# Attention work ordered by due time, the even head's values copied by ScalarE, and the gate matmuls' operand read in memory order

### What is the reference?

```python
def attend(q, k, v, scale): ...          # softmax(q k^T * scale) v
o_diff = diff_attention(dq, dk, dv, p, lam_init)   # o1 - lam * o2, RMS-normed
o_gqa = attend(gq, gk, gv, GQA_HEAD_DIM ** -0.5).reshape(b, t, -1)
o_mla = attend(mq, mk, mv, (MLA_NOPE + MLA_ROPE) ** -0.5).reshape(b, t, -1)
...
g = jax.nn.gelu(y.reshape(b, t, SSM_WIDTH))        # y: output of the SSM scans
z = g @ p['ssm_w_glu'].astype(F32)
out = z[..., :SSM_WIDTH] * jax.nn.sigmoid(z[..., SSM_WIDTH:])
mixed = jnp.concatenate([o_diff, o_gqa, o_ssm, o_mla], axis=-1).astype(h.dtype)
```

### Which lines change?

It has three parts. (1) The matmuls of values are told apart into the even head's (`pve`) and the odd head's (`pvo`), and the even one signals by itself at a unit's end. VectorE's `ce` keeps only the transposition; the copy of the even head's values becomes `ke` on ScalarE. The next holder of the even bank waits for both.

```diff
-    def pe_pv(l, i):
+    def pe_pv(l, i, e):
         u, k = STEPS[i]
         g, h, _ = UNITS[u]
         for w in sPE.new((a_ex, (l, i))):
             pe.wait_ge(*w)
-        at = 0
         nk = 12 if g < 2 else 2
         parts = keys_of(u, k)
         for j, (_, vt, qc) in enumerate(parts):
             n = qc.stop - qc.start
-            for e in range(2):
-                if k == 0 and j == 0:
-                    for w in sPE.new(*hold[obank(u, e)]):
-                        pe.wait_ge(*w)
-                ins = pe.matmul(bank(obank(u, e))[:, qc], lhsT=V4[:, vt, h["v"], 64 * e:64 * e + 128], rhs=pT[i % 3][:, at:at + n],
-                                start=(k == 0 and j == 0), stop=(g == 2 and j == 1) or (g < 2 and k == nk - 1),
-                                skip_group_check=True)
-                at += n
-        ins.then_inc(*pe_pv_c.mark((l, i)))
+            at = (2 * j + e) * n
+            if k == 0 and j == 0:
+                for w in sPE.new(*hold[obank(u, e)]):
+                    pe.wait_ge(*w)
+            ins = pe.matmul(bank(obank(u, e))[:, qc], lhsT=V4[:, vt, h["v"], 64 * e:64 * e + 128], rhs=pT[i % 3][:, at:at + n],
+                            start=(k == 0 and j == 0), stop=(g == 2 and j == 1) or (g < 2 and k == nk - 1),
+                            skip_group_check=True)
+        if e:
+            ins.then_inc(*pe_pv_c.mark((l, i)))
         if k == nk - 1:
-            for e in range(2):
-                hold[obank(u, e)] = [(v_un, (l, u, e))]
+            if e == 0:
+                ins.then_inc(*pe_even.mark((l, i)))
+            hold[obank(u, e)] = [(v_un, (l, u, e))] + ([(a_un, (l, u))] if e == 0 else [])
...
+        if name == "ke":
+
+            for w in sACT.new((pe_even, (l, LAST[u])), *([(g_un, (l, u - 2))] if u >= 2 else []),
+                              *([(v_un, (l, "dif", u - 2))] if u >= 2 and UNITS[u - 2][2][0] == "d" and UNITS[u - 2][2][2] else [])):
+                act.wait_ge(*w)
+            act.copy(Ob[u % 2][0:64, :], bank(obank(u, 0))[0:64, :]).then_inc(*a_un.mark((l, u)))
+            return
...
-            for w in sDVE.new((pe_pv_c, (l, LAST[u])), *([(g_un, (l, u - 2))] if u >= 2 else []),
+            for w in sDVE.new((pe_even if i == 0 else pe_pv_c, (l, LAST[u])), *([(g_un, (l, u - 2))] if u >= 2 else []),
                               *([(v_un, (l, "dif", u - 2))] if u >= 2 and UNITS[u - 2][2][0] == "d" and UNITS[u - 2][2][2] else [])):
                 dve.wait_ge(*w)
             b = bank(obank(u, i))
             here, there = slice(64 * i, 64 * i + 64), slice(64 - 64 * i, 128 - 64 * i)
             if u in ON_ACT:
-                dve.tensor_copy(Db[u % 2][here, :], b[there, :])
+                ins = dve.tensor_copy(Db[u % 2][here, :], b[there, :])
             else:
 
-                dve.transpose(out=Db[u % 2][there, :], in_=b[there, :])
-            dve.tensor_copy(Ob[u % 2][here, :], b[here, :]).then_inc(*v_un.mark((l, u, i)))
+                ins = dve.transpose(out=Db[u % 2][there, :], in_=b[there, :])
+            if i:
+                ins = dve.tensor_copy(Ob[u % 2][here, :], b[here, :])
+            ins.then_inc(*v_un.mark((l, u, i)))
...
+            for w in sPOOL.new((a_un, (l, u)), (a_ax, (l, "rae", u)) if u in ON_ACT else (v_un, (l, "rt", u)),
```

```diff
-                                rhs=ygT[:, kc, :, 64 * g:64 * g + 64].rearrange("p s k -> p k s"), start=(kc == 0), stop=(kc == 1))
+                                rhs=ygT[:, kc, :, 64 * g:64 * g + 64], start=(kc == 0), stop=(kc == 1))
...
-            dve.tensor_scalar(glu_t[f], bank(7), -42.0, None, op0=MAX).then_inc(*v_ax.mark((l, "z2c", f, g)))
+            dve.tensor_scalar(glu_t[f].rearrange("p (k s) -> p k s", s=8), bank(7).rearrange("p (s k) -> p k s", s=8), -42.0, None, op0=MAX).then_inc(*v_ax.mark((l, "z2c", f, g)))
...
-            tt(Ht[:, 4 + f, g * 512:(g + 1) * 512], bank(7), glu_t[f], MUL).then_inc(*v_ax.mark((l, "zout", f, g)))
+            by_token = lambda t: t.rearrange("p (k s) -> p k s", s=8)
+            tt(by_token(Ht[:, 4 + f, g * 512:(g + 1) * 512]), bank(7).rearrange("p (s k) -> p k s", s=8), by_token(glu_t[f]), MUL).then_inc(
+                *v_ax.mark((l, "zout", f, g)))
```

```diff
+    score=("pe", 0.59, 0.435), pve=("pe", 0.37, 0.218), pvo=("pe", 0.37, 0.218), S=("pe", 0.49, 0.33), y=("pe", 0.58, 0.41),
+    dsum=("pe", 0.38, 0.22), z2=("pe", 0.59, 0.44), z1=("pe", 0.59, 0.44), ada=("pe", 0.34, 0.2),
+    exp=("act", 1.02, 0.93), ral=("act", 0.63, 0.53), rae=("act", 0.63, 0.53), drl=("act", 0.7, 0.6), dre=("act", 0.64, 0.54),
+    ye=("act", 0.52, 0.42), yl=("act", 0.61, 0.51), yx=("act", 0.52, 0.42), ze=("act", 0.63, 0.53), zl=("act", 0.72, 0.62),
+    zx=("act", 0.63, 0.53),
...
+def attention_orders(ada, stage=215.0, step=1.05, first=40.0, urgent=3.0):
...
+            latest[y] = min([by] + [latest[z] - lag for z, lag in feeds[y]]) - KIND[y[0]][1]
+        return latest[x]
+
+    rank = {x: start_by(x) - (first if x[0] in ("ce", "co", "ke", "rr", "rt", "un", "dif", "dsq", "dsum", "drl", "dre", "dout") else 0.0)
+            for x in work}
+    left = {e: sorted((x for x in work if engine[x] == e), key=lambda x: rank[x]) for e in ("pe", "act", "dve", "pool")}
...
-            pick = min(can, key=lambda x: (work[x][3], x[1], x)) if can else None
+            can = [x for x in left[e] if start_of(x) <= now + 1e-9 and (e != "pe" or bank_free(x) <= now + 1e-9)]
+            pick = can[0] if can else None
+            if e == "dve" and pick and pick[0] not in ("ce", "co") and exps:
+
+                i = next((i for i in sorted(LAST.values()) if ("pve", i) not in landed), None)
+                if i is not None:
+                    due = landed[("exp", i)] + 0.6 if ("exp", i) in landed else now + (i - begun + 1.0) * step
+                    if due > now - 0.3 and now + KIND[pick[0]][2] > due + 0.5:
+                        can = [x for x in can if now + KIND[x[0]][2] <= due + 0.5]
+                        pick = can[0] if can else None
...
-                ok = start_of(stream[0]) <= now
-                turn = stream[0][0] != "pv" and not aside[e]
-                if ok and not (pick and turn):
+                t = start_of(stream[0])
+                slack = rank[pick] + behind - now if pick else 0.0
+                if t <= now + 1e-9:
+                    if not pick or (e == "act" and owed > 0.0 and slack > urgent):
+                        pick = stream[0]
+                elif pick and e == "act" and t < never and t - now < KIND[pick[0]][2] - 0.1 and owed > 0.9 and slack > urgent:
                     pick = None
```

More of the change, by code:

```diff
@@ L207, in attention_work, with put @@
+SIGNAL, TILE_LANDS, PARAMS_LAND, YG_LANDS = 0.15, 4.6, 8.0, 20.0
+FREES = dict(S="T", y="ys", dsum="drl", z2="z2c", z1="zout", ada="adac")
+ODD_LATER = False
 def attention_work(ada):
     work = {}
-    def put(name, engine, length, after, rank):
-        work[name] = (engine, length, after, rank)
+    def put(name, *after):
+        work[name] = list(after)
     for u, (g, _, dst) in enumerate(UNITS):
[L215 to L223, removed]
-        else:
[L225 to L241, removed]
@@ L242, in attention_work @@
-    for gp in range(8):
-        old = [("HP", gp - 1, 0), ("HP", gp - 1, 1), ("yg", gp - 1), ("scan", gp - 1, 1), ("y", gp - 1, 1)] if gp else []
-        put(("dec", gp), "dve", 0.65, old[3:4], 2)
-        for d in range(2):
[L246 to L291, removed]
+        old = [("un", u - 2)] if u >= 2 else []
@@ new lines, in attention_work @@
+        if u >= 2 and UNITS[u - 2][2][0] == "d" and UNITS[u - 2][2][2] == 1:
+            old += [("dif", u - 2)]
+        put(("ce", u), ("pve", LAST[u]), *old)
+        put(("co", u), ("ce", u), ("pvo", LAST[u]))
+        put(("ke", u), ("pve", LAST[u]), *old)
+        end = "rae" if u in ON_ACT else "rt"
+        put(("ral" if u in ON_ACT else "rr", u), ("co", u))
+        put((end, u), ("ral" if u in ON_ACT else "rr", u))
+        first, same, before = pair_of(u) if dst[0] == "d" else (None, None, None)
@@ new lines, in attention_work @@
+        if dst[0] == "m" or dst[2] == 0:
+            put(("un", u), (end, u), ("ke", u), *([("dout", same)] if same is not None else []))
+            continue
+        put(("un", u), (end, u), ("ke", u), ("un", first))
+        put(("dif", u), ("un", u))
+        put(("dsq", u), ("dif", u), *([("dsum", before)] if before is not None else []))
+        put(("dsum", u), ("dsq", u), *([("dout", before)] if before is not None else []))
+        put(("drl", u), ("dsum", u))
+        put(("dre", u), ("drl", u))
@@ new lines, in attention_work @@
+        put(("dout", u), ("dre", u))
+    for gp in range(8):
+        put(("dec", gp), *([("scan", gp - 1, 1)] if gp else []))
+        for d in range(2):
+            put(("S", gp, d), ("prm", gp), *([("HP", gp - 1, d)] if gp else []))
+            put(("T", gp, d), ("S", gp, d))
+            put(("W", gp, d), ("T", gp, d))
```

(150 more changed lines are left out.)

7 lines of the change are left out of this document (6 added, 1 removed).

### What does the profiler show before the change?

One profiled execution on the slowest core, in us unless ns is written; L12 is line 12 of the kernel. 1 busy time (PEld: TensorE's weight loads), 2 busy tenths in 40 slices (PEclk: granted clock), 3 DMA queues, 4 the chain that ended last, 5 costly groups with the idle time before them and its releaser, 6 DMA issues.

```text
span 1893.6 us, 25568 instructions; the slowest of 8 cores (1871.5 to 1893.6 us)
## 1 busy us (share of the span) xinstructions
PE 1581.4 (84%) x7766; PEld 709.8 (37%) x7766; DVE 1072.0 (57%) x1965; ACT 880.9 (47%) x1263; POOL 510.4 (27%) x658
## 2 busy tenths in 40 slices
PE   1657668777897999998998777787798999999995
PEld 0333224343333344444443323343332444444442
DVE  6663576987443666565335256698745473242334
ACT  3634558877782432111124366687788340302123
POOL 4244604766221002222310320277621000000000
PEclk9888789999998999999999888899999999999997
DMA  9753705443549052323332840434332702323203
GB/s 181 220 145 103 95 7 109 89 95 57 105 92 185 19 112 45 67 62 73 69 87 106 181 87 5 110 82 89 64 74 67 160 3 45 67 38 74 45 1 134
DMA packets 95140, 163.14 MB, mean 86 GB/s; under 512 B 36784, under 2 KB 55856, under 8 KB 89248
## 3 DMA queue, kind: packets, MB, share of 16 engines
q0 software_dynamic: 37616, 76.11, 25.6%
q1 hardware_dynamic: 57392, 85.40, 14.2%
HBM read 195.55 MB, written 42.01 MB: 125 GB/s over the span
## 4 chain that ended last, share of the span: by engine, by line
PE 56%; DVE 18%; issue 9%; POOL 6%; DMA 5%; ACT 5%; SPq 0%; DVEq 0%; ACTq 0%; POOLq 0%
PE pp L1954 17%; PE pp L1930 16%; PE pp L1498 5%; PE pp L1519 5%; PE pp L1908 3%; DVE Qr L827 2%; PE pp L1245 2%; PE pp L1607 2%; DVE Xr L1708 2%; DVE Xr L1645 2%; PE pp L643 1%; DMA Ur<-wada 1%; DVE Xr L1629 1%; ACT Nr L637 1%; DMA ndk<-Xr 1%
## 5 line engine op out<-in xcount | busy, mean ns | idle before, releaser
L1532 ACT ACTIVATE Xr<-pp 128x1024 bf16<-128x1024 f32 x416 | 411.2, 1024 | 121.3 <-PE pp L1498 116.3
L1930 PE MATMUL pp<-Hr,Vr 128*128 128x512 bf16 x1536 | 341.0, 382 | 0.0
L1954 PE MATMUL pp<-Kr,Vr 128*128 128x512 bf16 x1536 | 338.0, 382 | 0.0
L1940 ACT ACTIVATE Vr<-pp 128x512 bf16<-128x512 f32 x192 | 114.5, 598 | 441.9 <-PE pp L1930 429.4
L1519 PE MATMUL pp<-Xr,Vr 128*128 128x512 bf16 (+1 forms) x896 | 258.8, 370 | 46.3 <-DVE Xr L1645 46.3
L1498 PE MATMUL pp<-Qr,Kr 128*128 128x512 bf16 (+1 forms) x896 | 254.5, 372 | 31.1 <-DVE Qr L1411 15.8
L1963 DVE SCALAR_TENSOR_TENSOR Xr<-pp,mod_sb,Xr 128x512 f32<-128x512 f32 x192 | 143.2, 750 | 160.6 <-PE pp L1954 159.4
L1930 PEld LDWEIGHTS pp<-Hr,Vr 128*128 128x128 bf16 x1536 | 150.9, 99 | 182.6 <-issue 5.9
L1954 PEld LDWEIGHTS pp<-Kr,Vr 128*128 128x128 bf16 x1536 | 150.9, 98 | 182.3 <-issue 4.6
L1946 DVE TENSOR_TENSOR Kr<-Vr 128x512 bf16<-128x512 bf16 x192 | 90.1, 477 | 192.7 <-ACT Vr L1940 192.6
L1245 PE MATMUL pp<-Hr,Xr 128*128 128x512 bf16 x480 | 135.0, 435 | 23.2 <-DVE Xr L1371 10.8
(11 more groups left out here) (215 smaller groups left out, 2018.7 us busy)
## 6 DMA issues: line engine op xcount, KB each, us to landing
Vr<-w POOLq DMA_DIRECT2D x32, 1024.0 KB, 10.7
Ur<-wada POOLq DMA_DIRECT2D x80, 256.0 KB, 4.3
Xr<-xT SPq DMA_DIRECT2D x4, 2048.0 KB, 15.2
Xr<-prm_dr SPq DMA_DIRECT2D x16, 512.0 KB, 3.9
Xr<-tab_dr SPq DMA_DIRECT2D x16, 384.0 KB, 4.5
xpark<-Xr SPq DMA_DIRECT2D x3, 2048.0 KB, 6.5
yT<-Xr SPq DMA_DIRECT2D x3, 2048.0 KB, 6.3
Xr<-win POOLq DMA_DIRECT2D x20, 256.0 KB, 6.7
```

The lines of the kernel that those rows point to most:

```text
L1532: act.activation(out=pT[i % 3], in_=PP[i % 2][:, :], func=AF.Exp, scale=UNITS[u][1]["sc"]).then_inc(*a_ex.mark((l, i)))
L1930: ins = pe.matmul(bank(b), lhsT=W1V[n % 4][:, c, m0:m0 + 128], rhs=Ht[:, c, g * 512:(g + 1) * 512], start=(c == 0), stop=(c == 7))
L1940: act.activation(out=rl[n % 4], in_=bank(PBANK["w1", l, q, g, j]), func=AF.Relu).then_inc(*a_rl.mark((l, q, g, j)))
L1954: ins = pe.matmul(bank(b), lhsT=W2V[2 + j // 4][:, j % 4, f * 128:(f + 1) * 128], rhs=aT[:, j, g * 512:(g + 1) * 512], start=(j == 0), sto ...
```

### What were the times without the change?

| what | before |
|---|---|
| time, median of 3 | 1894.13 us (1891.64 to 2068.94) |
| the profiled execution: its time, its span | 1894.65 us, 1893.6 us |
| spans of the eight cores | 1871.5 to 1893.6 us |
| mean granted TensorE clock, core 7 | 0.942 |

### Did it help?

Run time went down by 1.8%.

| what | before | after |
|---|---|---|
| time, median of 4 | 1895.99 us | 1861.23 us (1859.55 to 1861.38) |
| ratio, 95% interval | | 0.9818 [0.9804, 0.9831] |
| the profiled execution: its time, its span | 1894.65, 1893.6 us | 1861.38, 1859.8 us |
| spans of the eight cores, their median | 1871.5 to 1893.6, 1887.7 us | 1832.1 to 1859.8, 1849.5 us |

The kernel became 1.8% faster, 34.8 us. That lies inside the range forecast, 6 us above the forecast, and counts as within 2%.

The account below looks back on a forecast made before the run. The prediction took the attention stages to be bound by a ring of TensorE and ScalarE, neither full, with TensorE held. It summed 1894 - 65 (TensorE time) + 26 (ScalarE copies) = 1855 us, range 1828 to 1887 us.

Parts of the forecast that it names:

- TensorE's holds: Attention stages: in-order TensorE waits for bank copies and runs slow gate matmuls, delaying scores; removing both saves about 65 us.
- the fuller engine: Attention stages: ScalarE, given 48 copies (26 us), becomes fuller than TensorE as its idle time before exponentials, 121.3 us, shrinks.
- the ring: Attention stages: TensorE and ScalarE wait on each other, neither full; exponentials wait for scores, 121.3 us idle over both layers.
- The gate matmuls, 31 us forecast: Both layers' 48 gate matmuls, 1030 ns each, fall from 45 to about 14 us with the operand in memory order.
- The bank wait, 33 to 40 us forecast: Value matmuls wait 46.3 us for VectorE's copy out of the bank; 33 to 40 us of it should go.
- 26 us for the copies: Added cost on ScalarE in the attention stages: 48 copies at 0.55 us each, 26 us.
- For the new order alone I count nothing.: Order of the attention stages' tasks: it may save some stalls or make others, so nothing was counted.
- The way to the other side, late side tasks: Late SSM and gate, or side tasks before exponentials, add 25 us ScalarE stalls per stage: about 1935 us; over 2% slower, 0.08.

### Why the prediction held, and where its steps were off

**The main cause of the 34.8 us.** It is the gate matmuls, which fell from 1030 to 379 ns once they read their operand in memory order. The rest came from the copy on ScalarE and the new order, whose shares depend on each other and on the gate matmuls. The measured times (us):

| order | neither | copy on ScalarE | operand in memory order | both |
|---|---|---|---|---|
| by the old rule | 1896 | 1894.9 | 1877.8 | 1867.5 |
| by the new rule | not run | 1882.7 | 1883.7 | 1861.2 |

Reading the operand in memory order took 18 us off alone, 27 us with the copy already on ScalarE under the old rule, and 21 us in the new order. The copy took off 1 us under the old rule with the strided operand (ratio to the kernel before 1.0005 [0.9988, 1.0023]), 10 us under the old rule with the operand in memory order, and 22 us in the new order. The new order took off 12 us with the copy and the strided operand (ratios 1.0005 and 0.9937 [0.9915, 0.996], intervals apart) and 6 us with both parts, which is less than the intervals; without the copy the kernel in the new order was 6 us slower, also less than the intervals. So the copy gained where the gate matmuls were out of the way, and most in an order made for it. Two limits remain. The two middle kernels of the lower row keep the order that was made for all three parts, so 21 and 22 us are prices in that order. And the medians carry a few us of noise: by the ratio (0.988 [0.9822, 0.9938]) the operand alone is worth 23 us, and the stages say 22.7 us.

**TensorE's holds set the pace.** The forecast said that each exponential waits for scores, which come late because TensorE, in order, is held by value matmuls that wait for a bank and by slow gate matmuls. With both holds shortened, the idle time ahead of the exponentials fell from 121.3 to 68.1 us, and ScalarE's busy share from the first to the last exponential of layer 1 rose from 81 to 92% (slowest core of each), so it became the fuller engine, as forecast. It held in part for the gate matmuls: with the strided operand put back into the changed kernel that idle time was 66.7 us, no more than before, and 14 of the 23 us by which the stages grew lay behind the last exponential, outside the ring.

**The gate matmuls, 31 us forecast.** The forecast took the matmul from 1.03 us down to its neighbours' price and counted all of it. The durations were right (0.65 us saved on each of 48; their busy time fell from 45.2 to 14.3 us with this part alone), but not all of it counts: with this part alone the attention stages, from a layer's first exponential to its first projection matmul, fell by 11.2 and 11.5 us of 15.6 each, and the time by 18 us. The neighbours' 0.29 us that the forecast took for matmuls of the same size is a mean over some of half the size too; those of 128x512 alone took 0.30 us, which changes nothing. The Trainium skill states on its page SBUF — State Buffer, section "Door 1: The DMA port swizzle (why `[64,N]` ≈ `[32,N]`)", that SBUF is read in lines of 16 bytes and that accesses which each go to a new line pay a penalty. The old operand's innermost step is 192 bf16 values, 384 bytes, so each access here goes to a new line, and the trace agrees with the rule: 1030 against 379 ns.

**The bank wait, 33 to 40 us forecast, less 26 us for the copies.** The wait fell by only 25 us (46.3 to 21.3), as the bank now waits for the slower of two engines, and ScalarE's copy ends 11.4 us of what is left; under the old rule, with the copy alone, it fell by 30.5 us (to 15.8). The copies took 27.2 us, as sized. The step that was off is the subtraction, which gave the copy a fixed worth of 7 to 14 us. It was worth 1, 10 or 22 us. With the copy alone under the old rule its cost counted in full: ScalarE's idle time ahead of the exponentials fell by 21.6 us, less than the 27.2 us of copies, and the exponentials took 5.0 and 5.4 us longer in the two layers. In the new order ScalarE does the copy where it would else wait for scores: with the copy put back on VectorE that idle time was 102.5 us in place of 68.1. Why slow gate matmuls take the copy's gain away under the old rule, no run shows.

**"For the new order alone I count nothing."** As a net figure this was close once both other parts are in: old and new order then differ by 6 us, less than their intervals. As a description it missed, since the order was worth 12 us beside the strided operand and nothing without the copy (6 us slower, within the intervals). And it moved much time about. Against the old rule, both with all else changed, the exponentials of layer 0 took 17 us less from first to last, and 16 us more passed between the last one and the projection; stage 1 was 15.4 us shorter, then 9.3 us went in the output projection.

**The way to the other side, late side tasks.** This did happen, in small. The last gate matmul began after the last exponential had ended (by 9.0 us in layer 1, median of the cores). From the last exponential to the first projection matmul it took 5.9 and 7.7 us longer than before in the two layers. The reload of the residual waited for the gate and met the MLP's weights in the DMA queues, and the projection of layer 1 took 55.3 instead of 46.0 us. That is 23 us of late side tasks in all, against 27 and 31 us by which the exponentials became shorter. With the gate due 50 us earlier the projection took 47.0 us, but the stages grew by 21.5 and 7.8 us and the kernel took 1885.5 us, so that loss is not simply to be had back. There the exponentials of layer 1 took 15.7 us longer; on the slowest cores ScalarE had 4 us more work between the first and the last of them and 11 us more idle time, whose cause stays open. In stage 0 the waits for the modulation tiles' weights grew from 13.1 to 30.5 us.

The errors had opposite signs: 31 us forecast for the gate matmuls and 18 to 27 measured, 7 to 14 us for the copy and 1 to 22 measured, nothing for the order and 0 to 12 us measured, nothing for late side tasks and 23 us measured. These terms overlap and do not add up to the time. They left 6 us, so the total came closer than its parts, which is luck. The forecast gave a gain of over 2% the higher chance, 0.52; what came, 1.8%, is the outcome that it gave 0.40.

### What carries over to other kernels?

In a ring of two engines, time put on the one that waits can be free, but not in every order and not beside every other hold: measure such a part alone, beside each other part and by taking it out of the whole, since here the same copy gave 1, 10 and 22 us. When a stage gets shorter, cut the execution at the next stage's first instruction and not at the last one of the main stream; side tasks that spill over the end hide in between, and with them whatever transfer waits for them. Leave a reordering to an engine that the trace shows to pay nothing for it, here VectorE's read of the bank, rather than to the matmul's moving operand.

### What did the runs show of the hardware?

- A bf16 matmul of 128x512 whose moving operand is read with an innermost step of 384 bytes took 1030 ns, in memory order 379 ns.
- VectorE read a bank of 128x512 f32 values in groups of 8 with a step of 64 values in 673 to 692 ns, and in order in 691 to 692 ns: no difference.
- The copy of 64x512 f32 out of the bank took 567 ns on ScalarE and 688 ns on VectorE.
- At the end of layer 1's attention, in the two windows of 10 us in which TensorE was busy for only 4.1 and 4.2 us, its mean granted clock was 0.70 and 0.66 of 2.4 GHz, so part of each was at 1.2 GHz; in the windows shown between them it was 0.79 and 1.00.
